# Three regroupings in a two-block transformer kernel: where modulation products, one gate row and the head loop's weight splits stand

## The chip, the cores and the metric

The kernel runs on one core of a Trainium2 chip. The metric is the device time of one launch in microseconds (us), lower is better. The engines are named as the profile names them: PE (TensorE matmul) and PEld (its weight load), DVE (VectorE), ACT (ScalarE), POOL (GpSimd), SP (SyncE, which here only issues DMAs).

## The reference

Two transformer blocks run one after the other on 256 tokens of width 1024, all in float32. The first block has two layers, with feed-forward parts, a pooling and state-space mixer and a latent-attention mixer; each part's result is scaled by a gate that comes from a modulation vector. The second block has one layer. What the change touches:

```python
def swiglu(h, w13, w2):
    a, b = jnp.split(h @ w13, 2, axis=-1)
    return (jax.nn.silu(a) * b) @ w2
...
def pool_ssd_mixer(h, w_in, pool_w, pool_scale, conv_w, conv_b, dt_bias, a_log, d_skip, norm_g, w_out):
    ...
    return jnp.concatenate([y_pool, y], axis=-1) @ w_out
...
def mla_mixer(h, positions, w_in, q_norm_g, w_uq, kv_norm_g, w_ukv, w_o):
    q = (rmsnorm(q_a, q_norm_g) @ w_uq).reshape(bsz, L, MLA_HEADS, QK_NOPE + QK_ROPE)
    kv = (rmsnorm(kv_a, kv_norm_g) @ w_ukv).reshape(bsz, L, MLA_HEADS, QK_NOPE + V_DIM)
    ...
        s = jnp.where(k_idx[None, :] <= q_idx[:, None], s, -jnp.inf)
        p = jax.nn.softmax(s, axis=-1).astype(v.dtype)
        return jnp.einsum("bhqk,bkhd->bqhd", p, v)
    ...
    return o @ w_o
```

The modulation vector is `silu(c) @ mod_w + mod_b`, 18,432 numbers from 72 MB of weights.

## The kernel before

**Products.** Every large product is made three times in a reduced float type: a weight block and an activation tile are each split into a high part (ACT copies the raw value into the narrower type, `w_hi`, L183) and a low part (DVE subtracts, `w_lo`, L189), and `triple` (L747 ff.) multiplies high by high, low by high and high by low. The weights come as a stream of 498 blocks of 512 KB in a ring of 6 (`raw`, `w_hi`, `w_lo`). SP loads a raw block as soon as DVE has made the low part of the one six before it (`lo_done`); ACT splits block h once TensorE has used block h-6 (`used`). `next_split` puts one such pair, ACT's and DVE's, at the place of the program where it is called.

**Order.** Nothing is scheduled by a tool: each engine runs its instructions in the order of the calls in the code, and semaphores (`tensor_steps`, `vector_steps`, `scalar_steps`, counters of one engine each) make engines wait for each other. A wait for `V.n` is a wait for everything that DVE has been given up to that place of the code, the splits' low parts left out.

**Feed-forward part.** `ffn` runs 11 bodies of six blocks. A body makes two tiles t = 0 and 1 of the hidden layer (96 matmuls), gates them (ACT `silu`, DVE product L1055, ACT high part, DVE low part L1058), and adds their down product (12 matmuls a tile) to four accumulators. In three of the five calls the bodies (in the third the first nine) also carry a piece of the modulation each: DVE makes 8 products `mod_products` (L339 and L342) of 128x512 elements, PE turns their sum into columns with 4 one-column matmuls (`mod_turn`, L351), and DVE adds the bias (`mod_add`, L359). In the first body of such a call (`opening`, L1045) the products stand behind the gating of their tile, and `mod_turn` stands behind the second down product; in all the other bodies the products stand ahead of the gating, and `mod_turn` behind the first down product.

**Gate rows.** A part's result is multiplied by a row `grow` that is the same on all partitions. `gate_row` (L733) makes it on POOL: a small product into `gcol`, a DMA store of 1024 single numbers to DRAM (L745), a wait for it, and a DMA that broadcasts the 4 KB to all partitions (L747). It first waits for `V.n` (L742). `add_residual` (DVE, L1163 and L1166) waits for the row. For the pooling and state-space mixer `gate_row` is called at L1230, at the mixer's start; its output product is the `rows_product` of L1803, 12 blocks, beside whose first two blocks the function `beside` has DVE and ACT normalize and split the mixer's result (its last DVE instruction is L1784).

**Head loop.** The latent attention's 16 heads run as a pipeline of 19 steps (L2432 ff.). Step s turns query and key of head s (`prep`, PE L2294, ACT L2302, in bank 4 of PSUM), does one piece of other products (a unit of keys and values, of queries, or of the output product, `out_unit`), and then the scores of head s-1, the turned weights of head s-2, the softmax of head s-1 and the values of head s-3 (PE L2367 into bank 7). In each odd step from 5 on `mix_tile` (PE L2391, ACT L2399, DVE L2405) turns and splits the finished pair of heads, also in bank 4: so it waits until ACT has emptied the bank of `prep`, and the next `prep` waits until DVE has read `mix_tile`'s turned tile. The splits stand at the end of steps 1, 2, 5, 6, 7 and of the even steps from 8 on.

## Time and profile before

| | us |
|---|---|
| median of 3 runs | 1879.24 (1875.81 to 1879.29) |
| the profiled execution | 1879.29 |
| its span, first to last instruction | 1877.4 |
| TensorE busy | 1747.7 (93%) |
| VectorE busy | 1253.4 (67%) |
| ScalarE busy | 880.9 (47%) |
| granted TensorE clock, mean | 0.968 |

The share of an engine is an average over parts that are bound by different things. A row of the timeline has the start in us, the duration, the engine, the line, the operation and the tiles; what stands in brackets is how long the engine was idle before it, and who ended that. Matmul ends are modelled, so a matmul's start is more to be trusted than its end. The clock is a share of 2.4 GHz: 1.00 is the upper level and 0.50 the lower, 1.2 GHz, and a mean between them is a mix of both.

### The profile page before, as it was taken

The numbers are of one execution on the slowest core, as the hardware profiler recorded it, in microseconds if no ns is written. First come the engines' busy times: TensorE is split into PE (matmuls) and PEld (weight loads), VectorE is DVE, ScalarE is ACT, GpSimd is POOL, SyncE is SP. The second block draws the span as 40 slices with busy tenths as digits, with TensorE's granted clock in tenths as the row PEclk, the third lists the DMA queues.
The fourth block names the chain that finished last, engine by engine and source line by source line (L and its number), as shares of the span: only waits on it lengthen the run. The fifth ranks groups of instructions, "written<-read, shape, count | busy, mean of one in ns | idle before, by whom it ended". The sixth has DMA issues, their size and how long they took to land.

```text
span 1877.4 us, 32609 instructions
## 1 busy us (share of the span) xinstructions
PE 1747.7 (93%) x11926; PEld 1601.4 (85%) x11926; DVE 1253.4 (67%) x2120; ACT 880.9 (47%) x1412; POOL 72.0 (4%) x119
## 2 busy tenths in 40 slices
PE   4899999799999999999989999898999899899998
PEld 4799988778999889998778999788977688779997
DVE  5777878558778778766556555599785465455554
ACT  1444457534444434444664444545255554554443
POOL 1000001100000000000000000100000000000000
PEclk9999999989999999999999999899799999999999
DMA  9798857647988688854335655344332155326652
GB/s 349 252 304 294 288 140 199 138 163 250 305 296 288 175 324 300 292 170 135 113 91 156 190 183 182 129 146 148 106 92 72 46 180 180 112 79 207 185 184 73
DMA packets 123655, 352.75 MB, mean 188 GB/s; under 512 B 9850, under 2 KB 52874, under 8 KB 114224
## 3 DMA queue, kind: packets, MB, share of 16 engines
q1 hardware_dynamic: 108128, 262.18, 44.3%
q10 hardware_dynamic: 12432, 78.65, 12.3%
q0 software_dynamic: 3008, 10.74, 1.7%
q8 instruction: 58, 0.95, 0.2%
q14 instruction: 29, 0.24, 0.0%
HBM read 347.31 MB, written 4.22 MB: 187 GB/s over the span
## 4 chain that ended last, share of the span: by engine, by line
PE 75%; DVE 13%; ACT 6%; issue 4%; DMA 2%; POOL 1%; ACTq 0%; DVEq 0%; POOLq 0%
PE ps L753 64%; DVE w_lo L189 3%; ACT w_hi L183 2%; DVE arena L2597 2%; PE ps L621 2%; PE ps L2983 1%; PE ps L351 1%; PE ps L2903 1%; DVE arena L342 1%; DMA arena<-in_small 1%; DVE resid L1166 1%; DMA arena<-in_mod_w 1%; PE ps L2961 1%; DVE tmp L1163 0%; DVE act_s L1163 0%
## 5 line engine op out<-in xcount | busy, mean ns | idle before, releaser
L753 PE MATMUL ps<-t_hi,w_hi 128*128 128x256 f32 (+1 forms) x2616 | 757.7, 290 | 21.1 <-DVE arena L2597 5.3
L753 PE MATMUL ps<-t_hi,w_lo 128*128 128x256 f32 (+1 forms) x2616 | 748.9, 286 | 0.0
L753 PE MATMUL ps<-t_lo,w_hi 128*128 128x256 f32 (+1 forms) x2616 | 748.9, 286 | 0.0
L753 PEld LDWEIGHTS ps<-t_hi,w_hi 128*128 128x128 f32 (+1 forms) x2616 | 507.8, 194 | 39.5 <-issue 18.0
L753 PEld LDWEIGHTS ps<-t_lo,w_hi 128*128 128x128 f32 (+1 forms) x2616 | 508.5, 194 | 2.1
L753 PEld LDWEIGHTS ps<-t_hi,w_lo 128*128 128x128 f32 (+1 forms) x2616 | 508.3, 194 | 0.3
L1027 DVE TENSOR_TENSOR w_lo<-raw,w_hi 128x1024 fp32r<-128x1024 f32 x258 | 313.8, 1224 | 155.8 <-ACT w_hi L1016 155.8
L189 DVE TENSOR_TENSOR w_lo<-raw,w_hi 128x1024 fp32r<-128x1024 f32 x240 | 289.7, 1225 | 176.6 <-ACT w_hi L183 176.5
L1016 ACT ACTIVATE w_hi<-raw 128x1024 fp32r<-128x1024 f32 x258 | 269.2, 1053 | 175.1 <-PE ps L753 174.7
L183 ACT ACTIVATE w_hi<-raw 128x1024 fp32r<-128x1024 f32 x240 | 249.0, 1053 | 154.2 <-PE ps L753 129.4
L753 PE MATMUL ps<-w_hi,g_hi 128*128 128x512 f32 x440 | 175.7, 399 | 6.2 <-DVE g_lo L1058 6.1
L342 DVE SCALAR_TENSOR_TENSOR arena<-arena,cact 128x512 f32<-128x512 f32 x231 | 173.2, 750 | 5.1
L753 PE MATMUL ps<-w_hi,g_lo 128*128 128x512 f32 x440 | 172.2, 391 | 0.0
L753 PE MATMUL ps<-w_lo,g_hi 128*128 128x512 f32 x440 | 171.7, 390 | 0.0
L1034 ACT ACTIVATE act_s<-ps 128x256 f32<-128x256 f32 x110 | 42.1, 383 | 194.4 <-PE ps L753 194.4
L753 PE MATMUL ps<-w_hi,t_hi 128*128 128x512 f32 (+1 forms) x272 | 106.1, 390 | 3.4 <-ACT arena L2185 1.5
L753 PEld LDWEIGHTS ps<-w_hi,g_hi 128*128 128x128 f32 x440 | 82.8, 188 | 25.0 <-issue 9.1
L753 PE MATMUL ps<-w_lo,t_hi 128*128 128x512 f32 (+1 forms) x272 | 103.1, 379 | 0.0
L753 PE MATMUL ps<-w_hi,t_lo 128*128 128x512 f32 (+1 forms) x272 | 103.0, 379 | 0.0
L2597 DVE SCALAR_TENSOR_TENSOR arena<-arena,cols 128x256 f32<-128x256 f32 x240 | 99.2, 491 | 0.0
L753 PEld LDWEIGHTS ps<-w_lo,g_hi 128*128 128x128 f32 x440 | 82.7, 188 | 17.9
L1036 ACT ACTIVATE g_hi<-act_s 128x256 fp32r<-128x256 f32 x110 | 45.9, 417 | 110.7 <-DVE act_s L1055 110.7
(337 smaller groups left out, 1656.6 us busy)
## 6 DMA issues: line engine op xcount, KB each, us to landing
raw<-in_stream SPq DMA_DIRECT2D x498, 512.0 KB, 4.4
arena<-in_mod_w ACTq DMA_DIRECT2D x72, 1024.0 KB, 7.2
grow<-gate_scratch POOLq DMA_DIRECT2D x6, 512.0 KB, 9.0
u_scratch<-u_keep ACTq DMA_DIRECT2D x1, 3072.0 KB, 33.8
arena<-u_scratch POOLq DMA_DIRECT2D x8, 256.0 KB, 3.3
small<-in_small POOLq DMA_DIRECT2D x1, 1368.0 KB, 24.9
resid<-in_x POOLq DMA_DIRECT2D x1, 1024.0 KB, 17.0
arena<-in_mem POOLq DMA_DIRECT2D x1, 1024.0 KB, 5.6
```

The lines of the kernel that those rows point to most:

```text
L183: E.activation(w_hi[:, s, :], raw[:, s, :], ACT.Copy).then_inc(hi_done, 1)
L189: VE.tensor_tensor(w_lo[:, s, :], raw[:, s, :], w_hi[:, s, :].bitcast(F32), ALU.subtract).then_inc(lo_done, 1)
L342: VE.scalar_tensor_tensor(out=total, in0=w, scalar=cact[:, k:k + 1], in1=total, op0=ALU.mult, op1=ALU.add).then_inc(mod_step, 1)
L351: last = TE.matmul(ps[7][:, at + j:at + j + 1], total[:, j * P:(j + 1) * P], cs("ones", 0, 1), start=True, stop=True)
L621: last = TE.matmul(in_bank(kt)[:, q * P:(q + 1) * P], src(q)[:, kt * P:(kt + 1) * P], rstd_diag[:, q, :], start=True, stop=True)
L753: last = TE.matmul(out, lhs, rhs, start=start and i == 0, stop=stop and i == 2)
L1016: E.activation(w_hi[:, s, :], raw[:, s, :], ACT.Copy).then_inc(hi_done, 1)
L1027: VE.tensor_tensor(w_lo[:, s, :], raw[:, s, :], w_hi[:, s, :].bitcast(F32), ALU.subtract).then_inc(lo_done, 1)
L1034: E.activation(act_s[:, t, 0:L], ps[4 + t][:, 0:L], ACT.Silu).then_inc(silu_done, 1)
L1036: E.activation(g_hi[:, t, :], act_s[:, t, L:2 * L], ACT.Copy).then_inc(gate_hi, 1)
L1166: VE.tensor_tensor(x[:, q, fs], x[:, q, fs], product[:, f, :], ALU.add).then_inc(V.sem, V.up())
L2597: VE.scalar_tensor_tensor(out=cv[:, tile, :], in0=cin[:, tile, k:k + L], scalar=col("dw_w", 8 * k + tile), in1=cv[:, tile, :], op0=ALU.mul ...
```

## The change

Three parts, which share no code:

1. In the first body of a feed-forward call with modulation, the special order of `opening` goes: products 0 and 1 stand ahead of the first low part, 2 and 3 behind it and ahead of the first gating, 4 to 7 likewise for the second tile, and `mod_turn` stands behind the first down product.
2. The gate row of the pooling and state-space mixer is no longer made at its start but inside its output product, behind the split that follows the second block.
3. In the head loop the splits stand directly behind the unit that frees their blocks (two in step 1, three in step 5, one in each odd step from 7 to 17), ahead of that step's `mix_tile`. `mix_tile` moves from bank 4 to the upper half of bank 7, no longer waits for `prep`'s copy, and `prep` no longer waits for it; instead `values`, which writes the lower half of bank 7, waits for `mix_tile`'s low part.

```diff
@@ rows_product
                         next_split(lo_later=kind is not None and group[0] == n_blk - 3)
+                if kind is not None and group[0] == 1:
+                    gate_row(kind)
@@ pe_body of ffn
-                    if t == (1 if first else 0) and mod is not None:
+                    if t == 0 and mod is not None:
                         mod_turn(pe, mod)
@@ dve_body of ffn
-                opening = static and i == 0
                 for t in range(2):
-                    if mod is not None and not opening:
+                    if mod is not None:
                         mod_products(dve, mod, range(4 * t, 4 * t + 2))
-                    if not (opening and t == 1):
-                        lo_next(dve, i, 2 * t, static)
+                    lo_next(dve, i, 2 * t, static)
                     gate_first = t == 1 and static and i == FG - 1
-                    if mod is not None and not gate_first and not opening:
+                    if mod is not None and not gate_first:
                         mod_products(dve, mod, range(4 * t + 2, 4 * t + 4))
...
-                    if opening and t == 1:
-                        lo_next(dve, i, 2, static)
-                    if mod is not None and opening:
-                        mod_products(dve, mod, range(4 * t, 4 * t + 4))
@@ the mixer's start
-        gate_row((mod_at(0, 5), 1.0))
@@ prep
-                pe.wait_ge(V.sem, max(roped if h < 10 else max(roped_rest.values()), max(mixed.values(), default=0)))
+                pe.wait_ge(V.sem, roped if h < 10 else max(roped_rest.values()))
@@ values
-                pe.wait_ge(V.sem, kept_out.get(h - 1, 0))
+                pe.wait_ge(V.sem, max(kept_out.get(h - 1, 0), max(mixed.values(), default=0)))
@@ mix_tile
-                pe.wait_ge(A.sem, max(gathered.values()))
                 for q in range(QT):
-                    last = TE.transpose(ps[4][:, q * P:(q + 1) * P], om[:, q, j * P:(j + 1) * P], ident)
+                    last = TE.transpose(ps[7][:, L + q * P:L + (q + 1) * P], om[:, q, j * P:(j + 1) * P], ident)
...
@@ out_unit
             if q == QT - 1:
                 blocks["pe"] += 1
+                if k < KT - 3:
+                    next_split()
+                elif k == KT - 3:
+                    next_split(lo_later=True)
@@ the loop over steps
                 kv_unit(1, 1, step, step == 1)()
+                if step == 1:
+                    next_split()
+                    next_split()
             elif step < 6:
                 q_unit((step - 2) // 2, (step - 2) % 2, step == 5)
+                if step == 5:
+                    for _i in range(3):
+                        next_split()
...
-            if step in (1, 2, 5, 6, 7):
-                next_split()
-            elif step >= 8 and step % 2 == 0:
-                next_split(lo_later=step == 18)
```

**The first body of the second feed-forward call, on DVE.** L189 is a block's low part, L1055 and L1058 gate a tile, L339 and L342 are modulation products. Before:

```order
L189 TENSOR_TENSOR w_lo<-raw,w_hi 128x1024
L1055 TENSOR_TENSOR act_s<-ps,act_s 128x256
L1058 TENSOR_TENSOR g_lo<-act_s,g_hi 128x256
L339 TENSOR_SCALAR arena<-arena,cact 128x512
L342 SCALAR_TENSOR_TENSOR arena<-arena,cact 128x512 x3
L189 TENSOR_TENSOR w_lo<-raw,w_hi 128x1024
L1055 TENSOR_TENSOR act_s<-ps,act_s 128x256
L1058 TENSOR_TENSOR g_lo<-act_s,g_hi 128x256
L189 TENSOR_TENSOR w_lo<-raw,w_hi 128x1024
L342 SCALAR_TENSOR_TENSOR arena<-arena,cact 128x512 x4
```

With the change:

```order
L339 TENSOR_SCALAR arena<-arena,cact 128x512
L342 SCALAR_TENSOR_TENSOR arena<-arena,cact 128x512
L189 TENSOR_TENSOR w_lo<-raw,w_hi 128x1024
L342 SCALAR_TENSOR_TENSOR arena<-arena,cact 128x512 x2
L1055 TENSOR_TENSOR act_s<-ps,act_s 128x256
L1058 TENSOR_TENSOR g_lo<-act_s,g_hi 128x256
L189 TENSOR_TENSOR w_lo<-raw,w_hi 128x1024
L342 SCALAR_TENSOR_TENSOR arena<-arena,cact 128x512 x2
L189 TENSOR_TENSOR w_lo<-raw,w_hi 128x1024
L342 SCALAR_TENSOR_TENSOR arena<-arena,cact 128x512 x2
L1055 TENSOR_TENSOR act_s<-ps,act_s 128x256
L1058 TENSOR_TENSOR g_lo<-act_s,g_hi 128x256
```

The first gating now has four products ahead of it, the second all eight, where before none and four stood ahead.

**The end of the mixer's work on POOL.** L743 to L747 are the gate row, L1745 (L1740 with the change) is the root of the mixer's last norm. Before, the row stands ahead of all the mixer's POOL work:

```order
L1229 MEMSET arena 128x4x16
L739 UNCONDITIONAL_BRANCH
L743 TENSOR_SCALAR gcol<-modc 128x8
L745 DMA gate_scratch<-gcol 128x8x1
L747 DMA grow<-gate_scratch 128x1024
L1491 UNCONDITIONAL_BRANCH
L1502 TENSOR_TENSOR arena<-arena 128x270 x4
```

With the change:

```order
L1502 TENSOR_TENSOR arena<-arena,cst 128x16 x4
L1504 TENSOR_TENSOR arena<-arena 128x256 x4
L1737 UNCONDITIONAL_BRANCH
L1740 TENSOR_TENSOR st<-st 128x4
L739 UNCONDITIONAL_BRANCH
L743 TENSOR_SCALAR gcol<-modc 128x8
L745 DMA gate_scratch<-gcol 128x8x1
L747 DMA grow<-gate_scratch 128x1024
L492 UNCONDITIONAL_BRANCH
```

The row now stands behind that root and directly ahead of the norm that follows the output product; its wait is for the DVE instruction that was L1784.

**An odd step of the head loop on ACT.** L2336 (L2331 with the change) is the exponential that ends a step, L2302 (L2297) empties `prep`'s bank, L2399 (L2393) is `mix_tile`'s high part, L183 a weight block's. Before:

```order
L2336 ACTIVATE act_s,st<-act_s,st 128x128
L2336 ACTIVATE act_s,st<-act_s,st 128x256
L203 UNCONDITIONAL_BRANCH
L183 ACTIVATE w_hi<-raw 128x1024
L2299 UNCONDITIONAL_BRANCH
L2302 ACTIVATE arena<-ps 96x512
L2395 UNCONDITIONAL_BRANCH
L2399 ACTIVATE t_hi<-ps 128x256
L2351 UNCONDITIONAL_BRANCH
L2354 ACTIVATE tmp<-ps 128x384
```

With the change:

```order
L2331 ACTIVATE act_s,st<-act_s,st 128x128
L2331 ACTIVATE act_s,st<-act_s,st 128x256
L2294 UNCONDITIONAL_BRANCH
L2297 ACTIVATE arena<-ps 96x512
L203 UNCONDITIONAL_BRANCH
L183 ACTIVATE w_hi<-raw 128x1024
L2389 UNCONDITIONAL_BRANCH
L2393 ACTIVATE t_hi<-ps 128x256
L2346 UNCONDITIONAL_BRANCH
L2349 ACTIVATE tmp<-ps 128x384
```

The weight block's high part stood at the end of the even step; it now stands behind the odd step's unit, for whose end it waits, and directly ahead of `mix_tile`'s high part.

## Rows read from the trace of the kernel before

**Rows 1.** The page: busy time by engine, and the chain that ended last.

```profile
PE 1747.7 (93%) x11926; PEld 1601.4 (85%) x11926; DVE 1253.4 (67%) x2120; ACT 880.9 (47%) x1412; POOL 72.0 (4%) x119
...
PE 75%; DVE 13%; ACT 6%; issue 4%; DMA 2%; POOL 1%; ACTq 0%; DVEq 0%; POOLq 0%
```

**Rows 2.** Timeline of DVE, second FFN's first body: start us, us, engine, line, operation.

```profile
436.34 4.62 DVE L189 TENSOR_TENSOR w_lo<-raw,w_hi 128x1024 fp32r<-128x1024 f32 x4
440.88 0.42 DVE L1055 TENSOR_TENSOR act_s<-ps,act_s 128x256 f32<-128x256 f32 x1
...
442.13 0.48 DVE L339 TENSOR_SCALAR arena<-arena,cact 128x512 f32<-128x512 f32 x1
442.64 2.33 DVE L342 SCALAR_TENSOR_TENSOR arena<-arena,cact 128x512 f32<-128x512 f32 x3
```

**Rows 3.** Timeline of PE there: first down product; modulation columns.

```profile
444.50 0.40 PE L753 MATMUL ps<-w_hi,g_hi 128*128 128x512 f32 x1
...
452.35 1.05 PE L351 MATMUL ps<-cst,arena 128*128 128x1 f32 x8 [1.06 <-DVE arena L342]
```

**Rows 4.** Windows: length, busy PE, PEld, DVE, ACT, POOL, clock, DMA share, GB/s.

```profile
253.86:266.66 12.80, 10.71 (x55) 9.79 (x54) 9.24 (x17) 5.29 (x13) 2.53 (x4) 0.77 0.05 19
421.60:432.64 11.04, 8.74 (x58) 7.55 (x57) 9.13 (x17) 5.18 (x13) 2.56 (x4) 1.00 0.59 228
...
453.26:464.86 11.60, 11.60 (x99) 11.60 (x99) 10.02 (x15) 5.38 (x7) 0.00 (x0) 1.00 0.95 336
663.20:676.28 13.08, 13.08 (x98) 13.08 (x98) 9.06 (x14) 5.26 (x7) 0.00 (x0) 0.87 1.02 417
```

**Rows 5.** DMA issues, 471 to 496 us: count, KB each, us from issue to landing.

```profile
arena<-in_mod_w ACTq DMA_DIRECT2D x2, 1024.0 KB, 11.2
grow<-gate_scratch POOLq DMA_DIRECT2D x1, 512.0 KB, 9.8
gate_scratch<-gcol POOLq DMA_DIRECT2D x1, 4.0 KB, 12.5
```

**Rows 6.** DMA issues, 272 to 290 us, around the row that the change moves.

```profile
grow<-gate_scratch POOLq DMA_DIRECT2D x1, 512.0 KB, 4.9
gate_scratch<-gcol POOLq DMA_DIRECT2D x1, 4.0 KB, 11.3
```

**Rows 7.** Timeline of DVE around the end of the mixer's output product.

```profile
402.81 2.49 DVE L1784 TENSOR_TENSOR t_lo<-arena,t_hi 128x512 fp32r<-128x512 f32 x4
...
414.37 0.48 DVE L339 TENSOR_SCALAR arena<-arena,cact 128x512 f32<-128x512 f32 x1
...
421.60 0.69 DVE L1163 TENSOR_TENSOR tmp<-ps,grow 128x512 f32<-128x512 f32 x1 [0.25 <-PE ps L753]
```

**Rows 8.** Timelines of ACT and of DVE, one odd step of the head loop.

```profile
959.43 1.05 ACT L183 ACTIVATE w_hi<-raw 128x1024 fp32r<-128x1024 f32 x1
...
961.54 0.38 ACT L2399 ACTIVATE t_hi<-ps 128x256 fp32r<-128x256 f32 x1 [0.59 <-PE ps L2391]
...
960.51 1.23 DVE L189 TENSOR_TENSOR w_lo<-raw,w_hi 128x1024 fp32r<-128x1024 f32 x1 [1.25 <-ACT w_hi L183]
961.96 0.42 DVE L2405 TENSOR_TENSOR t_lo<-ps,t_hi 128x256 fp32r<-128x256 f32 x1 [0.23 <-ACT t_hi L2399]
```

**Rows 9.** Timeline of PE, that odd step and the next.

```profile
961.10 0.41 PE L2391 MATMUL ps<-cst,arena 128*128 128x128 f32 x2 [0.52 <-ACT arena L2302]
...
962.33 0.78 PE L2367 MATMUL ps<-arena,tmp 128*128 128x64 f32 x6
...
968.90 0.30 PE L2391 MATMUL ps<-cst,arena 128*128 128x128 f32 x1 [0.53 <-ACT arena L2302]
```

**Rows 10.** Waits of PE in the head loop: us in total, times, longest.

```profile
PE ps L2391 <- ACT arena L2302: 3.9, 5, 1.4
PE ps L2367 <- DVE st L2375: 1.5, 1, 1.5
PE ps L2294 <- DVE t_lo L2405: 0.6, 1, 0.6
```

More of the change, by code:

```diff
@@ L987, in pe_body @@
                         if q == 0:
-                            if mod is not None and not late_mod and not first:
+                            if mod is not None and not late_mod:
                                 mod_turn(pe, mod)
@@ L2398, in _ @@
                 act.wait_ge(used, done)
-                E.activation(t_hi[:, slot, :], ps[4][:, 0:L], ACT.Copy).then_inc(A.sem, A.up())
+                E.activation(t_hi[:, slot, :], ps[7][:, L:2 * L], ACT.Copy).then_inc(A.sem, A.up())
             hi_at = A.n
@@ L2404, in _, with out_unit @@
                 dve.wait_ge(A.sem, hi_at)
-                VE.tensor_tensor(t_lo[:, slot, :], ps[4][:, 0:L], t_hi[:, slot, :].bitcast(F32), ALU.subtract).then_inc(V.sem, V.up())
+                VE.tensor_tensor(t_lo[:, slot, :], ps[7][:, L:2 * L], t_hi[:, slot, :].bitcast(F32), ALU.subtract).then_inc(V.sem, V.up())
             mixed[j] = V.n
             kt_ready[slot] = (V.n, hi_at)
-        def out_unit(k, q, parts=(0, 1)):
+        def out_unit(k, q):
             h = blocks["pe"]
@@ L2417, in _ @@
                     pe.wait_ge(A.sem, acc_free[q][1])
-                if q == 0 and 0 in parts:
+                if q == 0:
                     pe.wait_ge(lo_done, h + 1)
@@ L2421, in _ @@
                     pe.wait_ge(A.sem, kt_ready[slot][1])
-                for f in parts:
+                for f in range(2):
                     fs = slice(f * 512, (f + 1) * 512)
@@ L2428, in _ @@
                         acc_step[q, f] = T.n
-                if q == QT - 1 and 1 in parts:
+                if q == QT - 1:
                     last.then_inc(used, 1)
-            if q == QT - 1 and 1 in parts:
+            if q == QT - 1:
                 blocks["pe"] += 1
+                if k < KT - 3:
+                    next_split()
+                elif k == KT - 3:
+                    next_split(lo_later=True)
         for step in range(HEADS + 3):
```

## The prediction

> **What bounds the kernel now.** I read the page first: TensorE is busy for 93% of the span and is 75% of the chain that ended last [rows 1]. So work put beside TensorE costs nothing, and what counts is every place where TensorE waits. Then I took the three stretches that the change touches, one by one, in the timelines of the engines: what TensorE waits for there, what stands in front of that on its engine, and what the change puts in front of it. The last view is the granted clock of stretches, since a wait also changes the clock behind it.
>
> **Part 1, the first feed-forward bodies.** Prices: a modulation product 0.48 us for the first and 2.33 / 3 = 0.78 for each other, a low part 4.62 / 4 = 1.15, a gating product 0.42 [rows 2]. In the second call DVE makes four low parts from 436.34 and gates the first tile at 440.88; TensorE starts the down product at 444.50 [rows 2, 3]. With the change: three low parts to 439.8, products 0 and 1 (1.3) to 441.1, the fourth low part to 442.3, products 2 and 3 (1.5) to 443.8, gating 0.4, ACT's high part and DVE's low part 0.9 together: 445.1. TensorE waits 0.6. Then a low part that waits for ACT (to 446.9), two products (448.4), a low part (449.6), two products (451.1); gating, high and low part end at 452.4. TensorE has done its first down product (12 matmuls, 3 us) at 448.1 and now meets the modulation columns, which want all eight products: it waits until 451.1, works 1.0, waits for the low part at 452.4, works 3.0 and begins the next body at 455.3. Before it did at the end of the columns, 452.35 + 1.05 = 453.4 less an overlap of 0.1 [rows 3]. That is +1.9. The third call has the same order and the same entry, so +1.9 again. In the first call DVE is free long before the up products end (the weights had just been turned), the two products ahead of the first low part are hidden, and both orders end within 0.2 us of each other: 0. Sum 3.8. The removed waits (1.1 for the columns [rows 3], 0.9 for the low part) are inside these sums. Bounds: 0, if the bodies that follow absorb it (they run TensorE without a gap, see 453.26 to 464.86, 11.60 busy of 11.60 [rows 4], so I do not believe it), and 5.5, if the first call behaves as the others.
>
> **Part 2, the gate row.** At the old place the row costs nobody anything; its removal there gains nothing, since in the timeline TensorE has no wait for a weight block from 270 to 290. At the new place it waits for the last of `beside`'s DVE work, which ends at 402.81 + 2.49 = 405.30 [rows 7]. For the small product and its issue I put 0.65, an estimate; so the store starts at 405.95. A store of 1024 single numbers took 11.3 and 12.5 us [rows 5, 6] under load; I take 12.3, since weight loads and two modulation loads of 1 MB start with it: 418.3. The broadcast took 4.9 in a calm stretch and 9.8 in a loaded one [rows 5, 6]; here the loads that were held up follow the store, so I take 9.6 with its issue: 428.2. The first residual product started at 421.60 [rows 7]; it and all seven DVE instructions behind it, the norm, the transposes and the next feed-forward call are one chain. So +6.6. Bounds: 11.3 + 4.9 gives 422.5, +0.9; 12.5 + 9.8 with a late modulation load in front of the residual on DVE gives up to +9. (That load is issued 0.6 us ahead of the store; DVE wants it at 414.37 [rows 7] and has 6.8 us of products and low parts between it and the residual, so if it lands at 421 DVE itself is free at 428.)
>
> A loaded store holds others up: two modulation loads of 1 MB took 11.2 us beside one [rows 5]. The Trainium skill, "DMA: Bandwidth & Descriptors", section "Issuing engines are not separate DMA queues", says that DMAs of all issuing engines run on the same 16 DMA engines and interleave; by that rule the broadcast must share with the loads behind the store, which is the 9.8 and not the 4.9, and the sum stands at +6.6 instead of +2.
>
> **Part 3, the head loop.** Two steps took 968.90 - 961.10 = 7.80 us, and in the odd one TensorE waited 0.52 ahead of `mix_tile` [rows 9]; over the loop those waits are 3.9 us in 5 times, and 0.6 once for `prep` [rows 10]. These go. What comes: `values` of an odd step waits for `mix_tile`'s low part. Behind the end of that step's unit now stand, in line: release 0.2, ACT's block 1.05, DVE's block 1.23, `mix_tile`'s low part 0.42, release 0.1 [rows 8]: 3.0 us. (Before, ACT had begun that block at 959.43 [rows 8], ahead of `mix_tile`.) In these 3.0 us TensorE has only `mix_tile`, scores and turned weights, 962.33 - 961.10 = 1.23 [rows 9], started 0.15 before the unit's end. It waits 1.9. Steps 7, 9, 11, 13 and 15: 5 x 1.9 - 3.9 = +5.6. Step 5 has three blocks in front: by 4.62 for four [rows 2] 3.5, the rotary work of DVE before them 1.2 (an estimate, six small operations), the low part 0.4, releases 0.4, together 5.8 against 1.1 of work: +4.7, less 0.6: +4.1. Step 1 has two blocks in front of the first softmax, 2 x 1.05 + 1.23 = 3.3 us, of which TensorE's query unit hides about half: +1.7. Step 17 has only ACT's block in front: 1.5 us, of which 1.4 comes through, less 1.3 of the 1.5 that the last `values` now waits for DVE [rows 10]: +0.1. Sum 11.5. Bounds: if the waits that go are worth all their rows and the new one only DVE's 0.42 more, -2; if every odd step costs 2.3 and step 5 the whole of 5.8, 15.
>
> **The clock.** The stretch from the first residual product to the next feed-forward product took 11.04 us at clock 1.00 and 12.80 at 0.77, the same work [rows 4]. In 663.20 to 676.28 96 up products took 13.08 at clock 0.87 against 11.60 at 1.00 [rows 4], 1.5 more. So one fall of the clock to its lower level costs 1.5 to 1.8. The falls stand behind waits of TensorE, for the residual above all; none stands behind its 1.4 in the head loop [rows 10]. Waits longer than those that the kernel now has there are, with the change: one in part 1's second call, 3 us, 1.5 (the third call has its fall already, the 13.08); the transition of part 2, 1.8 and a little of the next body, 2; step 5 of part 3, 4.7 us of waiting, 2. Together 5.5. The waits of 1.9 in the odd steps I count with the 1.4, without a fall; rival A counts them otherwise.
>
> **The sum.** 3.8 + 6.6 + 11.5 + 5.5 = 27.4. The profiled execution took 1879.29, the median of the runs is 1879.24, so nothing is to be shifted: 1906.7, which I round to 1906.5.
>
> **The rivals.**
> *A. The clock falls in every odd step.* The new wait of 1.9 us is at the edge of what made it fall elsewhere. For it: six such waits. Against it: 1.4, the longest `mix_tile` wait [rows 10], made no fall. Price: six times 1.5, 1915.5. The Trainium skill's "TensorE: Matmul & The Clock Gate", section "HAM oscillation — how this bites in real kernels", describes just such a loop, which waits in every round and starts each at the lower clock; by it this rival would be the forecast.
> *B. The row lands early and the first bodies absorb their delay.* The store is 11.3 and the broadcast 4.9 (+0.9, no fall of the clock), part 1 is 0 with its fall; part 3 stays with 13.5. 1879.3 + 14.4 = 1893.7. For it: the row at 272 did land like this. Against: the load on the DMAs then was less.
> *C. Faster.* The place is `values` in the odd steps. If DVE reaches `mix_tile`'s low part within the 1.23 us of TensorE's own work, part 3 gains 4.5 us instead of losing; with part 2 at +0.9 and part 1 at 0 the kernel ends at 1875.7. It decides from the point where ACT's block could start before the unit ends. The waits of [rows 10] speak for it; against it, `used` is signalled by that unit's last matmul alone.
> *D. No effect*, that is all new waits hidden: 1879. Only if all three readings of the order are wrong.
>
> **How the numbers follow.** Forecast 0.62, A 0.13, B 0.16, C 0.05, D 0.04. The likeliest is 1906.5. Bounds of the forecast's terms (-2 on part 2, 1.5 on part 3, 2 on the clock, each way) make it 1899 to 1914; with A and B in, the range is 1892 to 1917. A change of 0.2%, 3.8 us, is about what a measurement of this kernel can tell. Faster by more: 0.04 (C, at -3.6, is half in it, and some luck). Within: 0.06 (D and the rest of C). Slower: 0.90.
>
> **What would show it.** Right: `values` waits for `mix_tile`'s low part in six odd steps at 1.9 us and once near 4.7; the first residual product of the mixer waits some 6.6 us, released by the DMA of the row; the modulation columns of the second call's first body wait 3 us for DVE. A wait of DVE for a modulation load ahead of the row would show the second bound of part 2. Wrong: a loop period that is still 7.8 us, a row that lands before 421.6, or a clock below 1.00 in every odd step.

## The result, and the profile after

The changed kernel took 1910.26 us, the median of four runs (1903.34 to 1911.39), against 1877.75 for the kernel before (1875.81 to 1879.29, four runs on the same chip). The ratio is 1.0166 with a 95% interval of 1.0139 to 1.0194: about 31 us slower. The profiled execution has a span of 1909.8 us against 1877.4, 32.4 more.

Two lines of the page of the kernel after, as in [rows 1]: busy time by engine, and the chain that ended last.

```profile
PE 1762.3 (92%) x11926; PEld 1613.6 (84%) x11926; DVE 1252.8 (66%) x2120; ACT 881.2 (46%) x1412; POOL 71.7 (4%) x119
...
PE 76%; DVE 13%; ACT 5%; issue 4%; DMA 2%; POOL 1%; ACTq 0%; DVEq 0%; POOLq 0%
```

The work is the same, 11926 matmuls and 2120 instructions of DVE. Yet PE is busy for 14.6 us more than in [rows 1], with a mean granted clock of 0.959 for 0.968, and it is idle for 17.8 us more (span less busy: 147.5 against 129.7). Those are the two halves of the 32.4. The prediction had 21.9 for waits and 5.5 for the clock.

Where it went, by the first residual addition of each stage (its start on DVE, counted from the one of the stage before). Beside the kernel after stand three kernels with one part of the change each, which are the first experiments below. All are differences to the kernel before, in us.

| stage | before | part 1 alone | part 2 alone | part 3 alone | after |
|---|---|---|---|---|---|
| start to the first feed-forward residual | 254.59 | -1.29 | +1.86 | -0.01 | +1.65 |
| mixer | 167.73 | -0.58 | +4.06 | -0.75 | +4.71 |
| second feed-forward call | 208.72 | +3.05 | +4.51 | +1.41 | +7.11 |
| third feed-forward call | 211.24 | +2.02 | +0.46 | -1.95 | -0.23 |
| latent attention with the head loop | 148.97 | +0.52 | -0.05 | +23.29 | +21.84 |
| fourth feed-forward call | 196.69 | -0.52 | -0.02 | -0.03 | -0.02 |
| the rest, to the end of the span | 689.5 | -4.4 | -2.8 | +0.6 | -2.7 |

In the first row of the kernel after, 0.7 us is the later arrival of the first loads (PE's first long wait ends at 25.8 instead of 25.1); the rest is a fall of the clock less 0.6 us of waiting. Part 2 alone has that fall too (+1.86), though it changes nothing in this stage, so the fall is not an effect of the change. Each column is one execution: differences of up to 2 us in a stage that a kernel's part does not touch (+1.41 and -1.95 for part 3) are one fall of the clock more or less, and one of that size is read as an effect only where a wait of the part stands behind it.

**The head loop.** Waits of PE in it, after: engine and line, what they waited for, us in total, times, longest. L2362 is `values`, L2399 the low part of `mix_tile`, L2309 the scores, L2289 `prep`.

```profile
PE ps L2362 <- DVE t_lo L2399: 13.1, 6, 4.7
PE ps L2362 <- DVE st L2370: 2.1, 2, 1.5
PE ps L2309 <- DVE st L2322: 1.5, 1, 1.5
PE ps L2289 <- ACT arena L2297: 1.4, 1, 1.4
```

The 3.9 in front of `mix_tile` and the 0.6 of `prep` in [rows 10] are gone, and 13.1 us stand in front of `values`. One odd step shows how (timeline: start us, us, engine, line, operation, idle time before it and what ended it).

```profile
964.85 0.39 PE L753 MATMUL ps<-w_lo,t_hi 128*128 128x512 f32 x1
965.08 0.38 PE L2385 MATMUL ps<-cst,arena 128*128 128x128 f32 x2
...
965.34 1.06 ACT L183 ACTIVATE w_hi<-raw 128x1024 fp32r<-128x1024 f32 x1 [0.66 <-PE ps L753]
...
966.30 0.37 ACT L2393 ACTIVATE t_hi<-ps 128x256 fp32r<-128x256 f32 x1
966.43 1.23 DVE L189 TENSOR_TENSOR w_lo<-raw,w_hi 128x1024 fp32r<-128x1024 f32 x1 [2.50 <-ACT w_hi L183]
...
967.57 0.42 DVE L2399 TENSOR_TENSOR t_lo<-ps,t_hi 128x256 fp32r<-128x256 f32 x1
...
968.13 0.41 PE L2362 MATMUL ps<-arena,tmp 128*128 128x64 f32 x2 [1.69 <-DVE t_lo L2399]
```

The unit ends at 965.24. `mix_tile` has been issued by then, but its two halves wait in the queues of ACT and of DVE behind the block of the unit; only at 967.99 is the low part done, and `values` starts at 968.13. Windows of that loop: length, busy PE, PEld, DVE, ACT, POOL, clock, DMA share, GB/s. The first is the loop from the first `prep` to the last `mix_tile`, then two periods of two steps.

```profile
926.65:1022.92 96.27, 78.10 (x449) 67.71 (x448) 37.65 (x143) 49.65 (x127) 1.81 (x3) 0.86 0.24 72
965.08:975.68 10.60, 8.91 (x50) 7.64 (x49) 3.86 (x16) 5.13 (x14) 1.24 (x2) 0.84 0.20 50
986.28:995.29 9.01, 7.32 (x49) 6.34 (x48) 3.86 (x16) 5.04 (x14) 0.00 (x0) 1.00 0.20 59
```

And the same stretch of the kernel before:

```profile
914.50:988.03 73.53, 65.82 (x450) 57.50 (x449) 38.10 (x143) 49.36 (x127) 1.82 (x3) 1.00 0.32 94
```

22.7 us more: 10.5 of idle time (18.2 against 7.7) and 12.3 of busy time for the same matmuls at clock 0.86 instead of 1.00. Both periods have the same wait of 1.69; the one that stays at clock 1.00 takes 9.01, the other 10.60. Before it was 7.80 [rows 9].

**The gate row.** POOL, around it:

```profile
406.78 0.24 POOL L743 TENSOR_SCALAR gcol<-modc 128x8 f32<-128x8 f32 x1 [12.12 <-DVE t_lo L1779]
407.32 1.00 POOL L745 DMA_DIRECT2D gate_scratch<-gcol  x1 [0.29 <-POOL gcol L743]
419.78 0.58 POOL L747 DMA_DIRECT2D grow<-gate_scratch  x1 [11.46 <-DMA gate_scratch<-gcol]
```

DVE, its last modulation product and the first residual product:

```profile
425.31 0.75 DVE L342 SCALAR_TENSOR_TENSOR arena<-arena,cact 128x512 f32<-128x512 f32 x1
427.96 0.69 DVE L1159 TENSOR_TENSOR tmp<-ps,grow 128x512 f32<-128x512 f32 x1 [1.89 <-DMA grow<-gate_scratch]
```

DVE is free at 426.06 and waits 1.89 for the row: the row ends last. But DVE is late itself by then. A weight block in front of these products came late, as ACT's high part and DVE's low part of it show:

```profile
422.30 1.06 ACT L183 ACTIVATE w_hi<-raw 128x1024 fp32r<-128x1024 f32 x1 [5.10 <-DMA raw<-in_stream]
423.39 1.23 DVE L189 TENSOR_TENSOR w_lo<-raw,w_hi 128x1024 fp32r<-128x1024 f32 x1 [3.48 <-ACT w_hi L183]
```

In the kernel before, ACT waits 1.66 us for PE at this place and DVE does not wait. The weight loads of this stretch take 13.3 us from issue to landing beside the store of the row (406 to 421), and 5.6 us in the kernel before (405 to 420). So even with the row in time DVE would have reached the residual some 3.4 us late (426.06 for 421.35, less the 1.3 that everything is later here), of the 5.0 that PE waits longer. The late modulation load that the prediction gave as the other bound is not what held DVE; a weight load did. PE, behind it:

```profile
433.44 3.76 PE L621 MATMUL ps<-arena,resid 128*128 128x128 f32 x16 [6.52 <-DVE resid L1162]
436.99 1.71 PE L351 MATMUL ps<-cst,arena 128*128 128x1 f32 x8
```

It was idle for 6.52 us where it had been for 1.50, and the transposes and columns then run at half the clock: from the first transpose to the first up product 8.53 us at clock 0.50 (window 433.44 to 441.97), before 5.50 at 1.00 (427.14 to 432.64).

**The first bodies.** PE in the second call's first body, as in [rows 3]:

```profile
459.89 1.72 PE L351 MATMUL ps<-cst,arena 128*128 128x1 f32 x8 [2.69 <-DVE arena L342]
461.47 0.77 PE L753 MATMUL ps<-w_hi,g_hi 128*128 128x512 f32 x1
```

The wait of 2.69 for the columns stands where the prediction had 3, and the columns take 1.72 instead of 1.05: the clock is low there too.

### The profile page after: what moved, and what is told of

The parts are those of the page before. It is cut to its first block, busy times and chain, and to the rows that moved or that the text cites. A ratio compares the mean times of both kernels' runs of the same rounds, so it can differ in the third digit from the quotient of the medians.

```text
span 1909.8 us, 32601 instructions
## 1 busy us (share of the span) xinstructions
PE 1762.3 (92%) x11926; PEld 1613.6 (84%) x11926; DVE 1252.8 (66%) x2120; ACT 881.2 (46%) x1412; POOL 71.7 (4%) x119
## 4 chain that ended last, share of the span: by engine, by line
PE 76%; DVE 13%; ACT 5%; issue 4%; DMA 2%; POOL 1%; ACTq 0%; DVEq 0%; POOLq 0%
PE ps L753 64%; DVE w_lo L189 3%; ACT w_hi L183 2%; DVE arena L2597 2%; PE ps L621 2%; PE ps L351 2%; PE ps L2903 1%; PE ps L2983 1%; DVE arena L342 1%; DMA arena<-in_small 1%; DVE resid L1162 1%; PE ps L2362 1%; DMA gate_scratch<-gcol 1%; PE ps L2961 1%; ACT t_hi L671 0%
## 5 line engine op out<-in xcount | busy, mean ns | idle before, releaser
L189 DVE TENSOR_TENSOR w_lo<-raw,w_hi 128x1024 fp32r<-128x1024 f32 x240 | 289.0, 1223 | 189.9 <-ACT w_hi L183 189.4
L183 ACT ACTIVATE w_hi<-raw 128x1024 fp32r<-128x1024 f32 x240 | 248.5, 1053 | 152.8 <-PE ps L753 140.5
L342 DVE SCALAR_TENSOR_TENSOR arena<-arena,cact 128x512 f32<-128x512 f32 x231 | 173.1, 749 | 4.8
```

Of the source, the lines that this page charges most:

```text
L183: E.activation(w_hi[:, s, :], raw[:, s, :], ACT.Copy).then_inc(hi_done, 1)
L189: VE.tensor_tensor(w_lo[:, s, :], raw[:, s, :], w_hi[:, s, :].bitcast(F32), ALU.subtract).then_inc(lo_done, 1)
L342: VE.scalar_tensor_tensor(out=total, in0=w, scalar=cact[:, k:k + 1], in1=total, op0=ALU.mult, op1=ALU.add).then_inc(mod_step, 1)
```

## The experiments

Each kernel starts from the kernel before unless it says otherwise. They ran in three sets; the kernel before had a median of 1879.3 in the first two sets and 1877.97 in the third, and each ratio is to its own set.

### Each part alone

Part 1 (`ffn`, the diff of the two edits is split further below), part 2 and part 3 as in the change, the two other parts left as before.

```diff
 part 2 alone:
-        gate_row((mod_at(0, 5), 1.0))
...
+                if kind is not None and group[0] == 1:
+                    gate_row(kind)
```

> The kernel before with part 1 alone (the first feed-forward bodies). The theory, read from the changed kernel: TensorE waits 2.7 us for the modulation columns in the first bodies of the second and third calls instead of about 1.9 us in two places, and one fall of the clock goes with each; in the first call it waits 0.6 us less and meets a fall. Sum +1.5 to +4 us, 1879 to 1882. The rival, that later bodies absorb everything: 1877.8 (no difference), with the residual of each call at the same distance from the one before it as in the kernel before.

> The kernel before with part 2 alone (the gate row of the mixer made in the output product). The theory: the row starts when the last low part has been made (about 405.3 us), lands 21 us later, near 426.5, and the first residual product waits for it, +5; the longer idle time of TensorE pulls its clock down in the norm's transposes and the next feed-forward products, another +4 to +5. Sum +9 to +10, 1887 to 1888. The rival, that the fall behind the residual costs no more than the 2 us that the prediction gave it: +7, 1885.

> The kernel before with part 3 alone (the head loop). The theory: TensorE waits 4.7 us at the values of step 5 and 1.7 us at those of steps 7, 9, 11, 13 and 15 (+10.5 of idle time in all), and nearly each of these waits is followed by a fall of the clock to its lower level, together another +12; the loop, from its first head to the residual, takes 99 us for 76.7, and the kernel 1900. The rival, the prediction's own: the waits alone and two falls, +13.5, 1891, loop 90 us. If the parts add, the three excesses of this set sum to 31 to 33.

Part 1: 1880.98, ratio 1.0011 (0.9999 to 1.0022). Part 2: 1887.03, ratio 1.0043 (1.0026 to 1.0060). Part 3: 1901.80, ratio 1.0117 (1.0098 to 1.0136). The three excesses are 1.7, 7.7 and 22.5 by the medians, 31.9 together, as much as the whole change (32.5): the parts add. Part 3 decides between its two theories: 22.5 and not 13.5, a loop of 96.5 us as in the kernel after, and at the same clock.

```profile
913.16:1009.64 96.48, 78.28 (x449) 67.56 (x448) 37.65 (x143) 49.44 (x127) 1.82 (x3) 0.86 0.24 72
```

Part 2 came out under its 9 to 10, nearer to the 7 of its rival. PE waits 6.48 us for the residual, and from its first transpose to the first up product it needs 8.53 us again, at clock 0.50; the weight block is late there too (ACT waits 5.13 us for its load), and DVE then waits 1.82 for the row.

### What makes `values` wait: the place of the block

Part 3 alone, and the block of an odd step split behind `mix_tile`:

```diff
                 blocks["pe"] += 1
-                if k < KT - 3:
-                    next_split()
-                elif k == KT - 3:
-                    next_split(lo_later=True)
...
                 mix_tile((step - 5) // 2)
+                for _i in range(3 if step == 5 else 1 if step < 19 else 0):
+                    next_split(lo_later=step == 17)
```

(and the three splits behind the unit of step 5 go.)

> Part 3 alone, but the blocks of an odd step (steps 5, 7, ... 17) are split behind mix_tile on ScalarE and VectorE and not ahead of it. The theory (the block between the unit and mix_tile's low part is what TensorE waits for): the wait for the low part goes or is under 0.5 us; a wait for the turned weights' copy, which now stands behind the block's high part, of up to 0.9 takes its place in part; no fall of the clock in the odd steps; the period of two steps is 7.8 to 8.3 us and the kernel 1877 to 1883. The rival (the moved transposes and the moved wait in values cost this, wherever the blocks stand): the period stays 9 us or more, kernel 1890 to 1900.

1879.78, ratio 1.0002 (0.9990 to 1.0015). The blocks behind `mix_tile` instead of ahead of it, and the kernel can't be told from the kernel before. In the traces, from the first head to the residual, it needs 79.6 us, for 100.1 with part 3 alone and 76.75 before: 20.5 of the 23.3 come back. Waits of PE in that loop:

```profile
PE ps L2314 <- DVE st L2327: 1.5, 1, 1.5
PE ps L2294 <- ACT arena L2302: 1.4, 1, 1.4
PE ps L2367 <- DVE st L2375: 1.4, 2, 0.7
PE ps L2314 <- DVE st L2375: 1.3, 1, 1.3
PE ps L2367 <- DVE t_lo L2404: 1.3, 1, 1.3
```

None of them stands in steps 7 to 15, where two steps take 7.45 us at clock 1.00, less than the 7.80 of before. What is left: the 1.5 of step 2's scores, behind the two blocks that are still early in step 1; the 1.3 of `values` in step 5, where the low part stands behind the rotary work of that step's unit on DVE (six operations from 938.77 on), and as long (1.27 and 1.28) in two runs below whose blocks stand elsewhere; the 1.3 of step 6's scores, behind the three blocks of step 5; and the last two steps. I had feared a wait of up to 0.9 for the turned weights' copy; it did not come.

### The two halves of part 3

The moved splits alone, with `mix_tile` in ps[4] and its waits as before:

```diff
             if q == QT - 1 and 1 in parts:
                 blocks["pe"] += 1
+                if k < KT - 3:
+                    next_split()
...
-            if step in (1, 2, 5, 6, 7):
-                next_split()
-            elif step >= 8 and step % 2 == 0:
-                next_split(lo_later=step == 18)
```

> The kernel before with the moved splits of part 3 alone: mix_tile stays in ps[4] with its wait, and the next prep (not values) waits for its low part. The theory (a block ahead of mix_tile's low part delays whoever reads it first): prep has the 0.8 us of values more in front of it, so it waits about 0.9 us in the odd steps and 3.8 in step 5; the 0.5 us ahead of mix_tile go; fewer falls of the clock; period 8.1 to 8.3 us, kernel 1885 to 1890. The rival (the cost lay in the new bank and in the wait of values, the places cost nothing): 1878 to 1881.

1886.28, ratio 1.0043 (1.0029 to 1.0058). Here `prep` waits instead of `values`, as foretold: 0.98 behind steps 7, 9, 11 and 13 and 3.98 behind step 5, and the period is 8.26 or 8.27 four times over, without a fall of the clock between step 7 and step 15.

```profile
PE ps L2294 <- DVE t_lo L2405: 7.9, 5, 4.0
```

The other half: ps[7], no wait of `mix_tile`, `values` waiting for its low part, the splits where they were.

```diff
-                    last = TE.transpose(ps[4][:, q * P:(q + 1) * P], ...
+                    last = TE.transpose(ps[7][:, L + q * P:L + (q + 1) * P], ...
...
-                pe.wait_ge(A.sem, max(gathered.values()))
```

> The kernel before with the other half of part 3: mix_tile in the upper half of ps[7] without its wait, values waiting for its low part, prep not, and the splits at the ends of steps where they were. The theory: mix_tile no longer waits 0.5 to 1.4 us (3.9 in all), prep no longer 0.6; ScalarE has its block behind it when mix_tile comes, so values waits 0.3 or less in an odd step; period 7.4 to 7.6, kernel 2 to 4.5 us faster, 1874 to 1877. The rival (values waits for the low part as long as mix_tile did for ScalarE): 1879.

1880.39, ratio 1.0001 (0.9987 to 1.0016), so the rival held: `values` now waits in steps 7 to 15 for 0.43 to 0.59 us, where `mix_tile` had waited 0.52 in the last three of them (1.41 and 0.94 in the first two), and 1.27 in step 5.

```profile
PE ps L2367 <- DVE t_lo L2404: 2.6, 4, 1.3
...
PE ps L2367 <- ACT tmp L2354: 1.2, 2, 0.6
```

The period is 7.75 to 7.91. Taking a wait away from one instruction gave nothing, as its result is still late. In step 13, for one, the low part of `mix_tile` stands on DVE directly behind that of the block, though its high part was done at 970.83:

```profile
970.11 1.22 DVE L189 TENSOR_TENSOR w_lo<-raw,w_hi 128x1024 fp32r<-128x1024 f32 x1 [1.25 <-ACT w_hi L183]
970.46 0.37 ACT L2398 ACTIVATE t_hi<-ps 128x256 fp32r<-128x256 f32 x1
971.25 0.42 DVE L2404 TENSOR_TENSOR t_lo<-ps,t_hi 128x256 fp32r<-128x256 f32 x1
```

In steps 7 and 9 ACT's copy of the turned weights ends later still.

Each half alone costs less (7 us, and nothing that can be told); together they cost 22. The moved wait in `values` shortens what PE can do beside the block by 0.8 us, and with 1.69 instead of 0.98 the clock falls in four steps of five, where it fell in none.

### Is it the wait that pulls the clock down?

Part 3 alone, and PE is given transposes of the identity into a bank that nobody reads at that time, in steps 7, 9, 11, 13 and 15.

```diff
+                if h % 2 == 0 and 4 <= h <= 12:
+                    pe.wait_ge(A.sem, gathered[h + 3])
+                    for _i in range(9):
+                        TE.transpose(ps[4][:, 0:P], ident, ident)
                 pe.wait_ge(A.sem, copied_p[h])
```

> Part 3 alone, and TensorE is given nine extra 128x128 transposes of the identity (about 1.5 us) in the five steps 7, 9, 11, 13 and 15, between the turned weights and the values, where it waited 1.69 us. They compute nothing; values starts when it did. The theory (the falls of the clock come from these waits and cost as much again): none of the four falls of these steps, the period of two steps is 9.0 us each time instead of 9.0 once and 10.6 four times, the loop takes 92 to 94 us for 99.7 and the kernel 1894 to 1896. The rival (the matmuls in these steps run slow for another reason, such as one fall in step 5 from which the clock does not recover): 1901 or more, since the extra work cannot help.

1896.75, ratio 1.0090 (1.0069 to 1.0112), 5 us less than part 3 alone although PE does 45 transposes more, and a little over the 1894 to 1896 expected. PE in step 7:

```profile
957.26 1.15 PE L2365 MATMUL ps<-cst 128*128 128x128 f32 x9
959.11 0.85 PE L2371 MATMUL ps<-arena,tmp 128*128 128x64 f32 x6 [0.70 <-DVE t_lo L2408]
```

Windows of its loop and of its first period:

```profile
917.17:1007.76 90.59, 77.30 (x494) 67.96 (x493) 37.65 (x143) 49.22 (x127) 1.82 (x3) 0.92 0.25 76
956.06:965.07 9.01, 8.30 (x59) 7.32 (x57) 3.86 (x16) 5.04 (x14) 1.25 (x2) 1.00 0.23 59
```

`values` starts no earlier (the nine transposes take 1.15 of the 1.69, 0.70 of waiting is left), but all four periods are 9.01 or 9.02, where three of the four had been 10.6. The loop is 5.9 us shorter at a clock of 0.92 for 0.86. So the falls in the odd steps come from these waits, and not from the long one in step 5, which is still there with its own fall.

### What makes the row late

Part 2 alone, and POOL, at its new place, waits for the count of V that it waited for at the old one:

```diff
-                pool.wait_ge(V.sem, V.n)
+                pool.wait_ge(V.sem, row_after.pop() if row_after else V.n)
...
-        gate_row((mod_at(0, 5), 1.0))
+        row_after.append(V.n)
```

> Part 2 alone, but GpSimd's gate column waits for the VectorE count that it waited for at its old place, not for the mixer's last low part; its place in GpSimd's own order is the new one. The theory (the wait for the last low part sets when the row lands): GpSimd is free at about 393 us, the row lands 16 to 21 us later and no later than 414, the residual product starts at 421.6 as before, and the kernel is back at 1877 to 1880. The rival (the load on the DMAs in this stretch, or GpSimd's own queue, makes the row late): the residual still waits for the row and at least 4 of the 8 us that part 2 cost stay, 1883 or more.

1878.53, ratio 0.9999 (0.9986 to 1.0012): all of it is back. POOL:

```profile
395.86 0.24 POOL L744 TENSOR_SCALAR gcol<-modc 128x8 f32<-128x8 f32 x1
...
406.62 0.58 POOL L748 DMA_DIRECT2D grow<-gate_scratch  x1 [9.22 <-DMA gate_scratch<-gcol]
```

It was held by its own work until 395.86, the broadcast took 5.3 us and landed at 412, and DVE's first residual product starts at 424.01 with PE as its releaser, as in [rows 7]. (This execution is 2.4 us late already at the mixer's last low part.) The weight blocks are in time again too: ACT waits 1.66 us for PE ahead of each of the last four. The late place in the queue costs nothing; the wait for the last low part does. It costs in two ways, by the row itself and by the weight loads that its store runs beside, and this run takes both away at once; what each alone would cost is not shown.

### The two edits of part 1

```diff
 the place of the columns alone:
-                    if t == (1 if first else 0) and mod is not None:
+                    if t == 0 and mod is not None:
```

```diff
 VectorE's order alone:
-                opening = static and i == 0
...
-                    if mod is not None and not opening:
+                    if mod is not None:
                         mod_products(dve, mod, range(4 * t, 4 * t + 2))
```

> One edit of part 1 alone: the modulation columns of a call's first body are taken behind the first down product (as in the change), while VectorE keeps the order it had (all of the second tile's gating and its low part ahead of products 4 to 7). The theory (the columns wait for product 7, whichever body it is): in the second call VectorE has product 7 at 452.3 as before, TensorE has done its first down product at about 447.6, so it waits 4.5 to 5 us in one piece, and the second down product stands behind the columns; next body 3 us later, in each of the three calls, some with a fall of the clock: +8 to +12, 1887 to 1891. The rival (the bodies behind absorb it): under +3.

> The other edit of part 1 alone: VectorE's new order (products 0 and 1 first, then low parts and products by turns), with the columns behind the second down product, as they were. The theory: product 7 is made 2.5 to 3 us earlier than before, so the columns wait for nothing; but the gated low part comes late, TensorE waits for it some 2.5 to 4 us ahead of the second down product; the next body begins 0.5 to 1.5 us later than before in the second and third calls, +1 to +5, 1880 to 1884. The rival (the order alone is better than before's, the place of the columns costs): 1876 or less.

1889.24, ratio 1.0052 (1.0032 to 1.0071), and 1882.81, ratio 1.0023 (1.0012 to 1.0035). PE in the second call's first body, the columns alone:

```profile
455.65 1.65 PE L351 MATMUL ps<-cst,arena 128*128 128x1 f32 x7 [4.95 <-DVE arena L342]
```

VectorE's order alone:

```profile
451.95 0.77 PE L753 MATMUL ps<-w_hi,g_hi 128*128 128x512 f32 x1 [4.03 <-DVE g_lo L1056]
```

Both at once:

```profile
448.80 1.05 PE L351 MATMUL ps<-cst,arena 128*128 128x1 f32 x8 [2.69 <-DVE arena L342]
450.14 0.49 PE L753 MATMUL ps<-w_hi,g_hi 128*128 128x512 f32 x1 [0.28 <-DVE g_lo L1056]
```

Either edit alone makes one long wait, 4.95 for the eighth product or 4.03 for the gated low part. Together they share one wait of 2.69, since the columns fill a microsecond of what the low part still needs. The old arrangement had two of 0.87 and 1.06.

### Two candidates that should beat the kernel before

The loop of the swapped kernel, with the blocks of steps 1, 2, 5, 6 and 7 at the ends of the steps as before; and the same with `mix_tile` of step 5 ahead of its query unit.

```diff
                 mix_tile((step - 5) // 2)
+                if 7 <= step < 19:
+                    next_split(lo_later=step == 17)
...
             if step in (1, 2, 5, 6, 7):
                 next_split()
```

```diff
             elif step < 6:
+                if step == 5:
+                    mix_tile(0)
                 q_unit(...)
```

> A candidate: the kernel before with the head loop of part 3 in ps[7], the blocks of steps 7 to 17 split behind mix_tile (not ahead of it), and those of steps 1, 2, 5, 6 and 7 at the ends of the steps as before. The theory (with the low part of mix_tile ahead of the block nobody waits in an odd step, and steps 1 and 5 keep their cover): period 7.45 as in the swapped run, no wait of 1.5 in step 1, loop 73 to 75 us for 76.7, kernel 2 to 4 us faster, 1875 to 1877. The rival (what the period gains is lost in steps 5 and 16 to 18, as in the run with the new bank alone): 1878.5 to 1881.

> The same candidate with mix_tile of step 5 ahead of its query unit and not behind it, so that its high and low parts stand ahead of the unit's copy on ScalarE and the rotary work on VectorE. The theory: the wait of values in step 5 (1.3 us in both runs with ps[7]) goes, 1 us less than the candidate above, 1874 to 1876. The rival (TensorE now waits ahead of mix_tile for the scaled head of step 4, which was hidden): the same time as the candidate above.

1877.22, ratio 0.9998 (0.9987 to 1.0008), and 1879.00, ratio 1.0000 (0.9987 to 1.0013). The first has the lowest span of all profiled kernels, 1873.2, and its last periods are 7.45; but from the first head to the residual it needs 75.95 us for 76.75, and 0.8 us can't be told from nothing. Step 5 kept its wait of 1.28, the first periods are 8.20 and 7.72, and `values` of the last steps waits 0.69 and 0.66, as the rival said. The second candidate loses that wait of step 5 and finds 1.57 two steps later, where the block from the end of step 6 now stands ahead of `mix_tile`'s halves on ACT and DVE, with a fall of the clock behind it and a period of 10.55. Neither beats the kernel before.

## Why the prediction came out as it did

The time came out where it was foretold (1906.5, range 1892 to 1917; 1910.26 measured), and slower, as foretold. But the waits were put too high and the clock far too low, and in the head loop a rival's mechanism held.

**The step that failed: the clock in the head loop.** The prediction wrote "The waits of 1.9 in the odd steps I count with the 1.4, without a fall" and gave the loop 2 us of clock. It was 12.3: a fall stood behind four of the five waits of 1.69, behind the wait of 1.49 that step 1's blocks make and behind those of the last steps too, and the one of step 5 was twice as long. A clock below 1.00 in the odd steps was one of the prediction's own signs of being wrong. This is rival A's mechanism, which had 0.13; its price of 9 for six falls fits the difference of about 10. The 1.4 of [rows 10] was a single wait, and the prediction took it for the price of five longer ones. Whether their length or their number made the difference, no run separates. The Trainium skill, "TensorE: Matmul & The Clock Gate", section "HAM oscillation — how this bites in real kernels", tells of a loop that waits for a DMA in each round and starts each at the lower clock. The trace has the same pattern in four of five odd steps, behind waits of 1.69 us for VectorE. But the waits in that example are 3 to 5 us long; when the prediction says that by it rival A would be the forecast, with waits of 1.9, it reads more into the example than it states.

**Part 3's waits: 11.5 foretold, 10.5 measured.** The odd step was read right: from the unit's end to `values` 2.9 us for 3.0, the wait 1.69 for 1.9, five times; period without a fall 9.01, for which the terms (7.80 less 0.52 plus 1.9) give 9.18. Step 5 waits 4.68 for 4.7, but the prediction's printed terms for it add to 5.5 and not to its 5.8, which would make 4.4: that hit is luck. Its signs name six odd steps where its sum has five; there were five. Behind step 1's blocks stand 1.49 in place of 0.33, +1.2 for +1.7. The last steps wait 1.5 and 0.7 for one of 1.5, +0.6 for +0.1. The waits that were to go (3.9 and 0.6) went.

**Part 2: 6.6 of waiting and 2 of clock foretold; 5.0 and 3.0 measured**, 7.7 by the median. The wait for the last low part was the cause, and the row's chain ended last as foretold. From the store's issue to the broadcast's it took 12.5 us for 12.3, the broadcast 8.1 for 9.6; the row landed at 427.9 for 428.2 (the prediction's printed terms add to 427.9), though everything ran 1.3 us later than before by then. What the prediction did not have is the late weight block, which held DVE until 426.06: the row was its last 1.89 us and not the whole of the delay. It had DVE late only as a bound, by a modulation load. The clock cost more: all transposes and the columns in front of the up products ran at half, and in part 2 alone the second call is 4.5 us longer in all.

**Part 1: 3.8 and 1.5 foretold, 1.7 measured** (interval from nothing to 4). The order of the waits was as worked out, their size less: in the second call of part 1 alone PE waits 0.34, 2.69 and 0.28 for the 0.87 and 1.06 of before, +1.4 for +1.9. With the falls the second call is 3.1 us longer and the third 2.0, so the bodies behind do not absorb it, as rival B had it. The first call was to be 0; its waits are 1.3 us (1.00 and 0.28) for 1.9. In the trace the kernel is 3.2 us longer up to the last residual of the table, and the rest, which no part touches, is 4.4 shorter; but this execution was the fastest of its ten (1878.02, median 1880.98), so the two numbers say little of where the median's 1.7 comes from.

**The rest of the span** was taken as fixed. It was 2.7 us shorter at the same idle time, so the stages ahead of it took some 17.3 us of clock (14.6 and 2.7) where 5.5 were foretold. The smaller waits (17.8 for 21.9) and this rest offset 6.8 of those 11.8. The nearness of the total is owed in part to luck. The bounds that the prediction names for its forecast (2, 1.5 and 2) add to 5.5, not to the 7.5 of its 1899 to 1914; the measured time lies inside both, since 1906.5 plus 5.5 is 1912.

## What to carry to other kernels

When a wait moves to another instruction, follow its result through the queues of the engines that make it: what stands in front of it there is the wait, and in the head loop blocks of work issued ahead of the waited-for result instead of behind it made some 20 us of it. Look also at what a transfer runs beside: the weight loads beside the store of the row landed late, and with them the engine that the row was for. Price a new wait that recurs in a loop twice, once as time and once as clock, even if a single wait of nearly its size was harmless. And an order that helps in the steady part of a loop must be tried on its first and last steps by themselves; there the two candidates lost what they gained.

## What was not expected of the hardware

The same instructions take a different time from trace to trace, by where the clock falls. From the last residual row of the fourth feed-forward call (L2508) to the next stage's residual (L1168 before) no edit changes anything. The kernel before, part 1 alone and the kernel after, in that order of fences:

```profile
1195.45:1553.54 358.09, 331.20 (x2278) 291.29 (x2279) 264.30 (x648) 177.55 (x349) 12.37 (x17) 0.92 0.36 112
```

```profile
1198.66:1552.43 353.77, 326.36 (x2278) 286.08 (x2279) 264.31 (x647) 177.53 (x349) 12.36 (x17) 0.93 0.37 114
```

```profile
1230.51:1586.11 355.60, 328.94 (x2278) 288.79 (x2279) 264.36 (x647) 177.62 (x349) 12.37 (x17) 0.93 0.37 113
```

DVE is busy for 264.3 us in all three; PE's busy time and the length differ by the same 2 to 5 us. In part 3 alone the stretch takes 358.75. The clock's low stretches sit at other places relative to the work. Whether the work ahead moves them, or they differ from one execution of a kernel to the next, is not shown, as each kernel has one trace; the 29 runs of the kernel before in the last set range from 1873.86 to 1883.49, at mean clocks from 0.974 down to 0.967. So a gain of 1 to 3 us must be read from waits and periods at clock 1.00, as with the two candidates, and the time of one execution can come out 4 us off the local effects. What decides at which of several equal waits the clock falls (behind one of the five of 1.69 it did not) stays open.

The second is the size of a fall against its cause: a wait of 1.69 us, where a fall followed, cost another 1.59 in clock (10.60 less 9.01), and filling 1.15 us of it with useless transposes gave that back.
